# Output projection, dense tail, residual sums, norms and turns taken by stream and half, in a two-layer trunk

### Which function is being tuned?

```python
D_MODEL = 1024; SEQ = DEC_SEQ = 128; DEPTH = 2; D_FF = 2816; N_EXPERTS = 8; TOP_K = 2; D_FF_EXPERT = 3584

def rmsnorm(x, g):
    y = x * lax.rsqrt(jnp.mean(x * x, axis=-1, keepdims=True) + NORM_EPS)
    return y * g

def trunk_layer(x, mod, g1, g2, lp, ffn, ctx):
    sh1, sc1, gt1, sh2, sc2, gt2 = mod
    mix, new_ctx = token_mixer(rmsnorm(x, g1) * (1 + sc1) + sh1, lp, ctx)
    x = x + gt1 * mix               # mix = concat(o_gla, o_mla, o_ret, o_gqa) @ w_out
    x = x + gt2 * ffn(rmsnorm(x, g2) * (1 + sc2) + sh2)
    return x, new_ctx               # ffn: dense SwiGLU in layer 0, top-2-of-8 experts in layer 1
```

### What does the change do?

The output projection, until now page by page for both streams, runs by stream and by half of the 1024 columns, each part in one PSUM bank; the second gate is spread between the streams. The last four blocks of the dense stage's down products are kept back and run the same way. DVE adds each half to `x`, ACT sums its squares, and each stream has its own norm. The rows are no longer multiplied and then turned: PE multiplies `x` (as weights) by a diagonal matrix of the factors, which turns and scales at once. The turn of stream 0 lies before the last half of stream 1; the next stage begins with stream 0 (two blocks of gate and up, or pages 0 to 2 of the input projection), with the turn of stream 1 among them. Pages of `w_out`, and the last two of `down`, are released by the last half of stream 1. DVE and ACT each spread half of both streams.

```diff
+        OUT_BANKS = ((4, 5), (6, 7))
+        DOWN_BANKS = ((0, 1), (2, 3))
+        TURN_BANKS = (((4, 5), (6, 3)), ((0, 1), (2, 3)), ((4, 5), (6, 7)), ((0, 1), (0, 1)))
+        TAIL = 4
+        diag = o_scratch[:, 0, :].rearrange("p (s n) -> p s n", s=NS)
...
-                    sp.wait_ge(w_out_used, (KT // 2) * layer + i + 1)
+                    if i < KT // 2 - 1:
+                        sp.wait_ge(w_out_used, (KT // 2 - 1) * layer + i + 1)
+                    else:
+                        sp.wait_ge(y_half, 8 * layer + 4)
-                    sp.wait_ge(down_done, FF * (i + 1))
+                    if FF * (i + 1) < DENSE_BLOCKS:
+                        sp.wait_ge(down_done, FF * (i + 1))
+                    else:
+                        sp.wait_ge(y_half, 8 * (layer // 2) + 8)
...
-            def norm_turn(m):
-                for s in range(NS):
-                    pe.wait_ge(xn_ready, NS * m + s + 1)
-                    if m % 2:
-                        pe.wait_ge(gate_kept, m + 1)
-                    for kt in range(KT):
-                        ins = turn(ps[:, 2 * s + kt // 4, P * (kt % 4):P * (kt % 4) + P], row[:, s, P * kt:P * kt + P], ident)
-                    ins.then_inc(xT_done, 1)
+            def norm_turn(m, s):
+                pe.wait_ge(xn_ready, NS * m + s + 1)
+                if m % 2:
+                    pe.wait_ge(gate_kept, m + 1)
+                if m == 2 * L - 1 and s == 1:
+                    wait_normed(m, 0)
+                for kt in range(KT):
+                    ins = mm(ps[:, TURN_BANKS[m][s][kt // 4], P * (kt % 4):P * (kt % 4) + P], x[:, s, P * kt:P * kt + P],
+                             diag[:, s, :], start=True, stop=True)
+                ins.then_inc(xT_done, 1)
+            def wait_normed(m, s):
+                pe.wait_ge(h_ready, NS * m + s + 1)
+                pe.wait_ge(h_ready_act, NS * m + s + 1)
...
             def mixers_one(layer):
                 m1 = 3 * layer + 1
-                for i in range(4):
-                    project(layer, i)
+                wait_normed(2 * layer, 0)
+                project(layer, 0, (0,))
+                project(layer, 1, (0,))
+                if layer:
+                    norm_turn(2 * layer, 1)
+                    pe.wait_ge(xs_added[1], 2 * 2 * layer)
+                project(layer, 2, (0,))
+                wait_normed(2 * layer, 1)
+                for i in range(3):
+                    project(layer, i, (1,))
+                project(layer, 3)
                 gla_turn(layer)
...
-                for i in range(KT // 2):
-                    key = ("w_out", layer, i, 0)
-                    wait_page(pe, key)
-                    b = page(key).rearrange("p (k n) -> p k n", k=2)
-                    for s in range(NS):
-                        for half in range(2):
-                            for k in range(2):
-                                kt = 2 * i + k
-                                ins = mm(ps[:, 4 + 2 * s + half, :], hT[:, kt, P * s:P * s + P],
-                                         b[:, k, HALF * half:HALF * half + HALF], start=(kt == 0), stop=(kt == KT - 1))
-                    ins.then_inc(w_out_used, 1)
-                spread_gate(layer, 1)
+                for s in range(NS):
+                    for half in range(2):
+                        if s == 1 and half == 1:
+                            norm_turn(2 * layer + 1, 0)
+                        for kt in range(KT):
+                            key = ("w_out", layer, kt // 2, 0)
+                            if s == 0 and half == 0 and kt % 2 == 0:
+                                wait_page(pe, key)
+                            b = page(key).rearrange("p (k n) -> p k n", k=2)
+                            ins = mm(ps[:, OUT_BANKS[s][half], :], hT[:, kt, P * s:P * s + P],
+                                     b[:, kt % 2, HALF * half:HALF * half + HALF], start=(kt == 0), stop=(kt == KT - 1))
+                            if s == 1 and half == 1 and kt % 2 == 1 and kt < KT - 1:
+                                ins.then_inc(w_out_used, 1)
+                        ins.then_inc(y_half, 1)
+                    if s == 0:
+                        spread_gate(layer, 1)
+            def gate_up_of(layer, blk, s):
+                u, k = blk // FF, blk % FF
+                for kind, o in (("gate", 0), ("up", 256)):
+                    wv = page((kind, layer, u, 0)).rearrange("p (k n) -> p k n", k=KT)
+                    for kt in range(KT):
+                        ins = mm(ps[:, 4 + blk % 4, o + P * s:o + P * s + P], wv[:, kt, P * k:P * k + P],
+                                 hT[:, kt, P * s:P * s + P], start=(kt == 0), stop=(kt == KT - 1))
+                if s == 1:
+                    ins.then_inc(gu_done, 1)
+            def down_part(layer, s, half, blk):
+                dv = page(("down", layer, blk // FF, 0)).rearrange("p (b n) -> p b n", b=2)
+                ins = mm(ps[:, DOWN_BANKS[s][half], :], f_hid[:, blk % 4, P * s:P * s + P],
+                         dv[:, blk % FF, HALF * half:HALF * half + HALF], start=False, stop=(blk == DENSE_BLOCKS - 1))
+                if s == 1 and half == 1 and blk < DENSE_BLOCKS - 1:
+                    ins.then_inc(down_done, 1)
+                if blk == DENSE_BLOCKS - 1:
+                    ins.then_inc(y_half, 1)
...
             def dense(layer):
-                pe.wait_ge(h_ready, 2 * layer + 2)
-                pe.wait_ge(h_ready_act, 2 * layer + 2)
-                for blk in range(DENSE_BLOCKS + 1):
-                    if blk < DENSE_BLOCKS:
+                wait_normed(2 * layer + 1, 0)
+                wait_page(pe, ("gate", layer, 0, 0))
+                wait_page(pe, ("up", layer, 0, 0))
+                gate_up_of(layer, 0, 0)
+                norm_turn(2 * layer + 1, 1)
+                gate_up_of(layer, 1, 0)
+                wait_normed(2 * layer + 1, 1)
+                gate_up_of(layer, 0, 1)
+                for blk in range(1, DENSE_BLOCKS + 1):
+                    if blk == 1:
+                        gate_up_of(layer, 1, 1)
+                    elif blk < DENSE_BLOCKS:
                         u, k = blk // FF, blk % FF
                         if k == 0:
...
+                    if blk - 1 < DENSE_BLOCKS - TAIL:
...
+                for s in range(NS):
+                    for half in range(2):
+                        if s == 1 and half == 1:
+                            norm_turn(2 * layer + 2, 0)
+                        for blk in range(DENSE_BLOCKS - TAIL, DENSE_BLOCKS):
+                            pe.wait_ge(hid_ready, blk + 1)
+                            down_part(layer, s, half, blk)
             def route():
                 pe.wait_ge(params_in, 16 * (N_PARAMS * L + 1))
-                pe.wait_ge(h_ready, 2 * L)
-                pe.wait_ge(h_ready_act, 2 * L)
+                norm_turn(2 * L - 1, 1)
+                wait_normed(2 * L - 1, 1)
...
+            def norm_squares(m, s):
+                for half in range(2):
+                    cols = slice(HALF * half, HALF * half + HALF)
                     if m:
-                        act.wait_ge((x0_mixed, x_mixed)[s], m)
-                    else:
-                        act.wait_ge(x_in, 32)
-                    a_.activation(row[:, s, :], x[:, s, :], ACT.Square, accum_out=stat[:, s:s + 1]).then_inc(sq_ready, 1)
-
-            def norm_spread(m):
-
-                act.wait_ge(xT_done, NS * m + 2)
+                        act.wait_ge(xs_added[s], 2 * m - 1 + half)
+                    a_.activation(row[:, s, cols], x[:, s, cols], ACT.Square, accum_out=stat[:, 2 * s + half:2 * s + half + 1])\
+                        .then_inc(sq_ready, 1)
...
+            def norm_rows(m, s):
+                part, var = stat[:, 4 + s:5 + s], stat[:, 6 + s:7 + s]
+                dve.wait_ge(sq_ready, 2 * (NS * m + s) + 1)
+                link(v.tensor_scalar(part, stat[:, 2 * s:2 * s + 1], 1.0 / D, EPS, ALU.mult, ALU.add))
+                dve.wait_ge(sq_ready, 2 * (NS * m + s) + 2)
+                v.scalar_tensor_tensor(var, stat[:, 2 * s + 1:2 * s + 2], 1.0 / D, part, ALU.mult, ALU.add).then_inc(var_ready, 1)
+                if m == 2 * L:
+                    return
+                if m == 0:
+                    dve.wait_ge(const_in, 16)
+                dve.wait_ge(rstd_ready, NS * m + s + 1)
+                v.tensor_scalar(diag[:, s, :], ident, stat[:, 8 + s:9 + s], None, ALU.mult).then_inc(xn_ready, 1)
...
+            def add_half(m, s, half, y, gate):
+                cols = slice(HALF * half, HALF * half + HALF)
+                link(v.tensor_tensor(row[:, s, cols], y, gates[:, gate, s, cols], ALU.mult))
+                v.tensor_tensor(x[:, s, cols], x[:, s, cols], row[:, s, cols], ALU.add).then_inc(xs_added[s], 1)
+                if half == 1:
+                    dve.wait_ge(xs_added[s], 2 * m)
+            def add_rows(m, gate, banks, y0):
+                for s in range(NS):
```

(115 more changed lines are left out.)

12 lines of the change are left out of this document (6 added, 6 removed).

### What does the profiler show before the change?

How to read it: one execution, slowest core, us unless ns; L and a number is a source line. 1 busy time by engine, 2 the same in 40 slices (tenths; PEclk the granted TensorE clock), 3 DMA queues, 4 the chain that set the end, 5 groups by cost and what they waited for, 6 DMA issues and landing times.

```text
span 1688.9 us, 41786 instructions
## 1 busy us (share of the span) xinstructions
PE 1565.0 (93%) x19604; PEld 1003.5 (59%) x19605; DVE 291.4 (17%) x730; ACT 218.8 (13%) x573; POOL 114.1 (7%) x182
## 2 busy tenths in 40 slices
PE   3999789999979998699999999999999999999895
PEld 0776447777758764465555555555555555555552
DVE  0255410000031662310100100100100101001013
ACT  1121411000021122110100100100101101001001
POOL 5031212000000320010000000000000000001000
PEclk7999989999989998799999999999999999999998
DMA  9548933444433471869999999999999999999980
GB/s 332 169 156 312 400 118 105 155 157 157 157 119 106 173 296 55 318 257 388 392 387 392 382 388 388 385 385 390 379 389 389 382 387 390 380 387 393 378 331 27
DMA packets 213949, 491.09 MB, mean 291 GB/s; under 512 B 9286, under 2 KB 55014, under 8 KB 207622
## 3 DMA queue, kind: packets, MB, share of 16 engines
q1 hardware_dynamic: 206876, 469.32, 75.6%
q0 software_dynamic: 6896, 19.04, 3.2%
HBM read 478.06 MB, written 10.26 MB: 289 GB/s over the span
## 4 chain that ended last, share of the span: by engine, by line
PE 78%; DMA 10%; DVE 6%; ACT 3%; issue 2%; SPq 0%; POOL 0%; DVEq 0%; POOLq 0%; ACTq 0%
PE ps L1157 29%; PE ps L1177 14%; DMA arena<-in_moe_w_up 10%; PE ps L1056 9%; PE ps L752 7%; PE ps L1064 4%; PE ps L1046 3%; PE ps L707 2%; PE ps L1164 1%; DVE o_scratch L1560 1%; PE ps L739 1%; PE ps L799 1%; PE ps L915 1%; DMA cond_raw<-in_c 0%; DVE hT L1535 0%
## 5 line engine op out<-in xcount | busy, mean ns | idle before, releaser
L1157 PE MATMUL ps<-arena,scratch 128*32 128x256 f32 x10752 | 607.6, 381 | 17.2 <-DMA arena<-in_moe_w_up 13.9
L1157 PEld LDWEIGHTS ps<-arena,scratch 128*32 128x32 f32 x10752 | 353.9, 110 | 245.1 <-issue 37.0
L1177 PE MATMUL ps<-arena,scratch 128*32 128x256 f32 x5376 | 300.5, 379 | 4.6 <-ACT scratch L1281 4.6
L1177 PEld LDWEIGHTS ps<-arena,scratch 128*32 128x32 f32 x5376 | 173.9, 110 | 120.4 <-ACT scratch L1281 6.4
L1884 DVE TENSOR_TENSOR scratch<-scratch,ps 128x128 f32<-128x128 f32 x168 | 48.3, 287 | 811.3 <-ACT scratch L1473 811.3
L752 PE MATMUL ps<-arena,hT 128*128 128x256 f32 (+1 forms) x704 | 156.6, 381 | 6.2 <-issue 6.2
L1056 PE MATMUL ps<-hT,arena 128*128 128x256 f32 x704 | 158.0, 383 | 3.0 <-issue 3.0
L1056 PEld LDWEIGHTS ps<-hT,arena 128*128 128x128 f32 x704 | 135.5, 193 | 30.8 <-issue 13.0
L1473 ACT ACTIVATE scratch<-ps 128x128 f32<-128x128 f32 x168 | 46.6, 277 | 788.7 <-PE ps L1157 788.7
L752 PEld LDWEIGHTS ps<-arena,hT 128*128 128x128 f32 x704 | 132.8, 193 | 24.9 <-issue 7.3
L1064 PE MATMUL ps<-arena,scratch 128*128 128x512 f32 x176 | 79.0, 592 | 0.0
(11 more groups left out here) (364 smaller groups left out, 833.2 us busy)
## 6 DMA issues: line engine op xcount, KB each, us to landing
arena<-in_moe_w_gate SPq DMA_DIRECT2D x112, 1024.0 KB, 12.5
arena<-in_moe_w_up SPq DMA_DIRECT2D x112, 1024.0 KB, 14.1
arena<-in_moe_w_down SPq DMA_DIRECT2D x112, 1024.0 KB, 14.3
arena<-in_w_mod SPq DMA_DIRECT2D x48, 1024.0 KB, 6.9
arena<-in_w_in SPq DMA_DIRECT2D x20, 1024.0 KB, 5.5
arena<-in_ffn_w_gate SPq DMA_DIRECT2D x11, 1024.0 KB, 5.6
arena<-in_ffn_w_up SPq DMA_DIRECT2D x11, 1024.0 KB, 8.1
arena<-in_ffn_w_down SPq DMA_DIRECT2D x11, 1024.0 KB
```

Of the source, the lines that this page charges most:

```text
L1157: ins = mm(ps[32 * g:32 * g + 32, 4 + i % 3, 0:256], e_h[:, kt, 32 * t:32 * t + 32], gate_up_pair(u, kt, g), start=(kt == 0), stop=(kt == ...
L1177: ins = mm(y_part(q, t), e_hidT[:, g, 32 * t:32 * t + 32], arena[:, at + QUARTER * q:at + QUARTER * q + QUARTER], start=(first and t % 2 = ...
```

### How fast was the old version?

| what | value |
|---|---|
| device time, median of three runs | 1692.19 us (1690.28 to 1692.3) |
| the profiled execution: own time / span of the trace | 1690.85 us / 1688.9 us |
| granted TensorE clock, mean over the span | 0.964 |
| PE busy | 1565.0 us (93%) |
| DVE, ACT, POOL busy | 291.4, 218.8, 114.1 us |
| DMA moved, mean rate | 491.09 MB, 291 GB/s |
| chain of waits, shares of the span | PE 78%, DMA 10%, DVE 6%, ACT 3%, issue 2% |

### What was predicted before the run?

PE was taken to bound the joins between stages, waiting through sums, norm and turn. Gains of 11.0 + 11.9 + 2.7 less 1.5 us gave 24.1 us, so 1668 us, range 1662 to 1677.

### Did it help?

New time over old: 0.9832, so faster.

The changed kernel took 1663.2 us (median of four, 1659.1 to 1665.2) against 1691.3 us (median of four; the 1692.19 us given ahead is that of three): a ratio of 0.9832, with a 95% interval of 0.9809 to 0.9855, or 28 us less. The profiled execution took 1663.97 us with a span of 1661.9 us.

The account below looks back on a forecast made before the run.

Parts of the forecast that it names:

- The first join: After layer 0's output projection: 14.3 us gap less 2.0 and 3.7, plus 2.8 from clock, less 0.4; gain 11.0 us.
- The second join: After the dense stage: 13.7 us gap less 3.7, plus 1.9 for the projection's cold start; gain 11.9 us.
- The strongest way to the other side: Some 260 128-column passes lose 21 us to weight loads, late pages stall 6 us: about 1695 us; chance slower 0.04.
- The third join: After layer 1's projection: routing needs both streams; only half-width steps and the other stream's turn saved; experts start 2.7 us earlier.
- should carry to the end: The experts' 2.7 us earlier start was to last to the kernel's end, since DMA rests after loading their first 14 pages.
- The other half of that step: Before the experts: later release of `w_out` pages should cost nothing, as 14 pages load early and DMA then rests (84 GB/s).
- Start and end: Doubled turns at the very start and shorter instructions at the end were to cost about 1.5 us.
- The clock alone: Experiments' rival at the joins: never-idle PE keeping its clock brings the gain, so useless products give 1661 to 1667 us.

### Why was the prediction right?

The kernel became 28.1 us faster (1691.3 to 1663.2 us). The forecast was 1668 us with a range of 1662 to 1677 us, so its direction held and the time lies inside the range, near the lower end. The joins named below are the ends of layer 0's output projection (first), of the dense stage (second) and of layer 1's output projection, with routing behind it (third). The change has an order ahead of a join, in which stream 0's product, sums and turn are done while stream 1's product still runs, and an order behind it, in which the next stage begins with stream 0 while stream 1's sums are worked off.

**The main cause** is that PE no longer waits at the joins between stages. In 20 us windows around the three joins PE was idle for 27.6 us before and 5.3 us after, 22.3 us of the 27.0 us by which the profiled span became shorter. The experiments divide the gain. With both orders by stream undone and the work by halves and the diagonal product kept, the kernel took 1679.3 us (median of 14 executions), with 17.1 us of idle time: by the times 12 us come from the finer steps and 16 us from the orders. The stages say it more narrowly. From layer 0's output projection to page 3 of layer 1's input projection, the stretch with the first two joins, the kernel before took 318.9 us, the one with both orders undone 315.4 and 315.2 us in two profiles 9.4 us apart in length, and the changed kernel 296.4 us: 3.6 us from the finer steps and 19 us from the orders. The finer steps bring 1.9 us more ahead of routing; the other 6 or so of their 12 us lie in the remaining stages, whose length differs by more than that between profiles of the same code, and no run here shows where they come from. Which of the finer steps (halves, the spread split over two engines) brings the 5.5 us was not tested.

The orders gain most together. With the order behind the joins undone the kernel took 1679.4 us (312.2 us in that stretch), hardly better than with neither; with the order ahead of them undone, 1672.5 us (304.8 us). Work behind the join must be there to fill the wait, and the order ahead of it must have stream 0 ready by then. Undoing the order ahead left a lead of 1.7 us between the parts of the last page, here and with both orders undone, so what the orders bring is a lower bound and what the finer steps bring an upper one.

**The first join**, forecast at 11.0 us: output projection to the first down product took 60.29 us before and 49.52 us after, 10.8 us less. The terms held: idle time of 8.8 us went, the 32 passes of the doubled turns took 3.74 us at full clock (forecast 3.7) against 3.68 us for 16 turns at a low clock, and the 64 passes that had taken 16.59 us took 14.29 us as 128 narrow ones (forecast 14.2 with the 0.4 us for narrower products).

**The second join**, forecast at 11.9 us: 11.7 us. Idle time of 10.0 us went, and the 128 passes of the projection took 27.65 us in place of 29.57 us. Input pages released later were not waited for: PE ran through them without a gap.

**The strongest way to the other side** was that weight loads would not hide behind passes of 128 columns. They did: 96 such passes took 10.72 us, 0.112 us each.

**The third join**, forecast at 2.7 us, gave 0.4 us in the profiled execution. From its output projection to routing it took 39.87 us in place of 42.05 us, 2.2 us less, and 38.9 to 40.6 us in the other profiles with the diagonal product, whatever their order, so the 2.7 us were a little too many. Routing, whose code is the same, then took 24.76 us in place of 23.02 us, with PE busy for 19.4 us in place of 18.0 us at a mean clock of 0.60 in place of 0.63. So the step that failed here is that the 2.7 us "should carry to the end", and what took them is the clock within routing. That is luck of this execution more than a fault of the step: with the order behind the first two joins undone and nothing else touched from the third join on, routing took 21.4 us at a clock of 0.68. The other half of that step, that weight pages released later cost nothing, held: the DMA still finished its 14 pages and fell to 29 GB/s before the first of them came free, and the expert stage took 941.84 us against 943.07 us.

**Start and end**, forecast to lose 1.5 us, gained 2.1 and 2.4 us in the profiled execution. The doubled turns at the start did cost PE time, but the 128 passes of the first projection behind them took 27.76 us in place of 29.30 us; the forecast had counted the clock only at two of the joins. This 1.5 us stands in every profile made from the changed kernel. Most of the rest is luck: the last eight passes took 3.69 us in place of 5.38 us here, but 5.2 to 5.4 us in five of the six other profiles with the same code, and the way to layer 0's output projection, 210.6 us here and 212.8 us before, took 210.0 to 213.9 us in the profiles with the same start. The mixers of layer 1, 1.6 us longer here, took 126.0 to 132.4 us with the same code. So the sum came out well partly because errors cancelled: the joins gave 22.9 us of the 25.6 us forecast, start and end 4.5 us in place of a loss of 1.5 us.

**The clock alone** is not the cause, but it is a real part. With both orders undone and useless products put into PE's waits, the clock stayed full at the first two joins and the kernel took 1673.0 us: 6 us better than with idle waits, 10 us short of the changed kernel (307.8 us in the stretch with the first two joins, against 315.2 and 296.4 us). The Trainium skill, "TensorE: Matmul & The Clock Gate", section "Part 1: The HAM clock gate", says that the throttled state is the default and that activity releases it; this agrees with the runs, in which the window around the first join had a clock of 0.61 with 8.8 us of idle time and 1.00 with none. The turns that took 2.05 us at full clock (2.4 GHz) took up to 3.75 us behind a wait, at a granted clock of 0.50 (1.2 GHz).

**The diagonal product** is no part of the gain: with multiplied rows and plain turns in the same places the kernel took 1663.3 us, and in its profile the three joins were 6.9 us shorter still. What this won was lost in the mixers of layer 0 at a lower clock; whether plain turns cause that stays open.

### What carries over to other kernels?

Where two independent streams pass through the same stages, a serial chain between stages (add, squares, power, turn) can be hidden without saving any work: let one stream finish early on one side of the join, and begin the next stage with it on the other side. Do both: at the first two joins the order ahead alone brought 3 us, the order behind alone 10 us, and the two together 19 us. Where nothing useful can be put in, even useless products in the wait brought about 6 us back through the clock. Before an order is credited, see what smaller steps alone do, and compare the stage that the change touches, not only whole times: here whole times gave the smaller steps 12 us, their stages 5.5 us.

### What did the runs show of the hardware?

One kernel's time can follow its granted clock closely. With both orders undone, fourteen executions of the same program lay between 1673.2 us at a mean clock of 0.977 and 1692.3 us at 0.962, 1.23 us for each 0.001; the kernel before, which has longer idle stretches at its joins, had a mean clock of 0.961 to 0.967 beside them and stayed within 1688 to 1697 us. The whole time of one profile of such a kernel is not enough: the first one here, at 1692.3 us, would have said that halves and the diagonal product bring nothing. Two profiles of it, 9.4 us apart, had the same idle time of PE (107.6 and 108.5 us) and agreed within 0.2 us at the first two joins; half of the difference lay in the mixers of layer 1, at a mean clock of 0.92 against 0.96. Why the clock falls in one execution of this program and not in another was not found.

Loading 128x128 float32 weights for a pass of 128 columns cost almost nothing extra: 0.112 us a pass, against 0.216 us (6.91 us for 32) for a pass of 256 columns.
